# Expert weight halves of a hierarchical MoE block: one issuing queue or two

## The chip, the cores and the metric

The kernel runs on one core of one Trainium2 chip. The metric is the device time of one execution in microseconds (us). A kernel is timed in several executions, of which the median counts; one further execution is recorded by the profiler, and all rows below are from that one.

## What is computed

One layer of a streaming encoder over 256 tokens of width 2048, all in float32. The last part is the one that matters here, a mixture of 32 experts in 4 groups of 8. Each token takes the best group and in it the best two experts.

```
proj  = x @ w_in                                    # q, k, v of two head groups
x     = layer_norm(ALPHA * x + concat(rms_norm(attn_a), rms_norm(attn_b)) @ w_out)
gate  = top-1 group, top-2 experts of it, softmax weights      # (256, 4, 8), two entries a token
for gi in range(4):
    h = silu(einsum('td,edf->tef', x, w_gate[gi])) * einsum('td,edf->tef', x, w_up[gi])
    y = y + einsum('tef,efd->td', h * gate[:, gi, :, None], w_down[gi])
out   = layer_norm(ALPHA * x + y)
```

An expert has three matrices of 2048 x 512 float32 (gate, up, down), 4 MB each. All 32 experts are used by some token, so all 403 MB of their weights are read in every execution.

## The kernel before

The program is written engine by engine, with semaphores set and waited for by hand. Up to about 390 us it does the projections, the attention, the output projection, the first layer norm and the routing. From there to about 1317 us it goes through the experts, and a second layer norm and the store of the result end it.

**Experts and blocks.** The tokens of an expert are gathered in blocks of 32 slots. An expert has at least one block, and the routing decides how many: `nb` and the number `g0` of blocks before the expert are read from the small table `blocks` at run time. The five engines run the same loop, experts outside and blocks inside. On TensorE (PE) and on SyncE (SP) the loop over the experts is unrolled when the program is built; on ScalarE (ACT), VectorE (DVE) and GpSimd (POOL) it is a loop at run time (`Fori`). The inner loop over the blocks is a run-time loop on all that have it.

**One block on PE.** Gate matmuls in two halves and up matmuls in two halves (L1309, 16 matmuls each), then adding the previous block's result to its tokens (L1292), folding the partial sums (L1323), picking the next block's tokens (L1269), and last the down matmuls in two halves (L1356). After each of the six halves PE raises a semaphore: `gate_begun`, `gate_filled`, `up_begun`, `up_filled`, `y_begun`, `y_filled`. Each counts the blocks that have read that half.

**Where the weights lie.** Each matrix comes in two halves of 2 MB, so an expert has six halves j = 0 to 5: gate, gate, up, up, down, down. There are nine places in SBUF for them (`HALVES = 9`), eight in `ring` and one in `reg_v`. The halves of all experts are numbered k = 6 e + j, and half k goes into place k mod 9. So it may be fetched when half k - 9 has been read by the last block of its expert. That is the half with j - 3 of the expert before (j = 3, 4, 5) or with j + 3 of the expert two before (j = 0, 1, 2): the places of the gate halves and of the first up half go to the next expert's up half and down halves, the place of the second up half to the gate half j = 0 two experts on, and the places of the two down halves to j = 1 (second gate half) and j = 2 (first up half) two experts on.

**The queue.** SP issues all 192 halves, in the order of k, with one DMA each (L458). Ahead of each it waits until the half that lay in the place has been read by all blocks of its expert (L469 to L477; the count to wait for, `ends`, is read from `blocks` once per expert). The first nine halves are issued while the output projection and the layer norm still run. When a half has landed, its place's semaphore `half_landed` goes up, and PE waits for it ahead of the half's matmuls. After the last half SP fetches two rows for the second layer norm into freed places.

**ACT in a block.** It copies the gate result out of PSUM (L744), takes the exponential for the silu (L746), copies the next block's gathered tokens (L748), and after `y_filled` writes the block's scaled result `ye_hi` (L751).

**The second hardware queue.** ACT has a queue of its own (q10 in the profile; SP's is q1). Before the experts it is used for four small loads, among them the first layer norm's two rows (L702, L703), and for a swap of keys (L651, L652). During the experts it is empty.

Of the kernel before, what the change touches and what calls it, by code (L numbers as in the profile page):

```python
# [36 lines left out]
EXPERTS = GROUPS * EPG  # L37
# [8 lines left out]
HALVES = 2 * SLOTS + 1  # L46
# [3 lines left out]
EXPERT_HALVES = 6  # L50
# [10 lines left out]
BLOCKS = SEQ // BLOCK  # L61
# [25 lines left out]
def build(nc, x, w_in, rel_bias_a, sinks_b, gain_a, gain_b, w_out, ln1_g, ln1_b, w_group, b_group,  # L87
# [12 lines left out]
    with ctx:  # L100
        def sb(name, shape, dt=f32):
            return ctx.enter_context(nc.sbuf_tensor(name, shape, dt))

        def sem(name):
            return ctx.enter_context(nc.semaphore(name))
# [32 lines left out]
        blocks = sb("blocks", [1, 2 * EXPERTS], i32)  # L138
# [39 lines left out]
        half_ring = [ring[slot][:, h * UNIT // 2:(h + 1) * UNIT // 2] for slot in (3, 2, 0, 1) for h in range(2)]  # L178
# [13 lines left out]
        half_landed = [sem(f"half_landed{p}") for p in range(HALVES)]  # L192
# [94 lines left out]
        half_src = [v[:, :, h * UNIT // 2:(h + 1) * UNIT // 2] for v in (gate_v, up_v, down_v) for h in range(2)]  # L287
# [13 lines left out]
        def part_unit(i):  # L301

            if i < IN_PARTS:
                return IN_ORDER[i // PARTS], i % PARTS
            group, j = divmod(i - IN_PARTS, OUT_UNITS * PARTS // 2)
            return j // 2, group * 2 + j % 2
# [5 lines left out]
        def raw_part(i):  # L312

            return ring[i % PLACES // 2][:, place_cols(i, False)]
# [30 lines left out]
        def expert(e):  # L345

            return e // GROUPS + e % GROUPS * EPG

        def half_place(e, j):
            return (e * EXPERT_HALVES + j) % HALVES  # L350

        def half_count(e, j):

            return ((e * EXPERT_HALVES + j) // HALVES + 1) * 16

        def half_view(e, j, n):
            return half_ring[half_place(e, j)].rearrange("p (c n) -> p c n", n=n)

# [66 lines left out]
        @block.sync  # L425
        def _(sp):
            def x_half(half):
                cols = slice(half * D // 2, (half + 1) * D // 2)
                sp.dma_start(x_sb[:, :, cols], x_v[:, :, cols]).then_inc(x_landed[half], 16)

            x_half(0)
            for i in range(ALL_PARTS):
                u, q = part_unit(i)
                src = (win_v if i < IN_PARTS else wout_v)[:, q * PC:(q + 1) * PC, u * 512:(u + 1) * 512]
                if i == PARTS:
                    sp.wait_ge(ext_built, 1)
                    sp.dma_start(ext_dram.ap().rearrange("(a h) n -> h a n", a=2), ext_sb).then_inc(ext_stored, 16)
                if i >= PLACES:
                    sp.wait_ge(part_read, i - PLACES + 1)
                sp.dma_start(raw_part(i).rearrange("p (c n) -> p c n", n=512), src).then_inc(part_landed[i % PLACES], 16)  # L440
                if i == 0:
                    x_half(1)
                if i == 3 * PARTS:
                    sp.dma_start(sinks[:, :], sinks_b.broadcast_to([P, HEADS_A])).then_inc(consts_landed, 16)
                    sp.dma_start(gain_rows[0:8, :], gain_a[0].rearrange("(c p) -> c p", p=P)).then_inc(consts_landed, 16)
                    sp.dma_start(gain_rows[8:16, :], gain_b[0].rearrange("(c p) -> c p", p=P)).then_inc(consts_landed, 16)
                    sp.dma_start(w_route[:, :, 0:GROUPS], w_group[0].rearrange("(c p) n -> p c n", p=P)
                                  ).then_inc(consts_landed, 16)
                    sp.dma_start(w_route[:, :, GROUPS:], w_router[0].rearrange("(c p) n -> p c n", p=P)
                                  ).then_inc(consts_landed, 16)  # L450
                    sp.dma_start(b_route[:, 0:GROUPS], b_group.broadcast_to([P, GROUPS])).then_inc(consts_landed, 16)
                    sp.dma_start(b_route[:, GROUPS:], b_router.rearrange("l g e -> l (g e)").broadcast_to([P, EXPERTS])
                                  ).then_inc(consts_landed, 16)
                if i == IN_PARTS + PLACES - 1:
                    sp.dma_start(x_sb, x_v).then_inc(x_again, 16)

            def expert_half(e, j):
                sp.dma_start(half_ring[half_place(e, j)], half_src[j][expert(e)]  # L458
                             ).then_inc(half_landed[half_place(e, j)], 16)

            half_read = (gate_begun, gate_filled, up_begun, up_filled, y_begun, y_filled)
            ends = None
            for e in range(EXPERTS):
                for j in range(EXPERT_HALVES):
                    k = e * EXPERT_HALVES + j
                    if k < 2 * SLOTS:
                        sp.wait_ge(part_read, (44, 44, 47, 48, 49, 50, 52, 52)[k])
                    elif k < HALVES:
                        sp.wait_ge(x1_ready, OUT_UNITS)  # L469
                    else:  # L470
                        before_e, before_j = divmod(k - HALVES, EXPERT_HALVES)
                        if k == HALVES:
                            sp.wait_ge(blocks_ready, 1)
                        if before_j == 0:
                            ends = sp.value_load(blocks[0:1, EXPERTS + before_e + 1:EXPERTS + before_e + 2], min_val=1, max_val=64)
                        sp.wait_ge(half_read[before_j], ends)
                    expert_half(e, j)  # L477

            ends = sp.value_load(blocks[0:1, 2 * EXPERTS - 1:2 * EXPERTS], min_val=1, max_val=64)
            sp.wait_ge(up_filled, ends)
            sp.dma_start(ln2_gb[:, 0, :], ln2_g.broadcast_to([P, D])).then_inc(ln2_landed, 16)
            sp.dma_start(ln2_gb[:, 1, :], ln2_b.broadcast_to([P, D])).then_inc(ln2_landed, 16)

            for j in range(OUT_UNITS):
                cols = slice(j % 2 * D // 2, (j % 2 + 1) * D // 2)
                sp.wait_ge(y_final, j + 1)
                sp.dma_start(out_v[:, j // 2, cols], acc[:, j // 2, cols]).then_inc(out_stored, 16)
            sp.wait_ge(out_stored, 16 * OUT_UNITS)  # L490
# [123 lines left out]
        def _(act):  # L614
# [120 lines left out]
            act.wait_ge(blocks_ready, 1)  # L735
            act.wait_ge(xg_filled, 2)
            a.copy(xg, ps[:, 2, :]).then_inc(xg_ready, 1)
            with act.Fori(0, EXPERTS) as e:
                nb = act.value_load(blocks[0:1, bass.ds(e, 1)], min_val=1, max_val=BLOCKS)
                g0 = act.value_load(blocks[0:1, bass.ds(e + EXPERTS, 1)], min_val=0, max_val=64)  # L740
                with act.Fori(0, nb) as b:
                    n = g0 + b
                    act.wait_ge(gate_filled, n + 1)
                    a.copy(gu_turned[:, 0], ps[:, 0, :].rearrange("p (m c) -> p m c", c=FC)).then_inc(gate_sb, 1)  # L744
                    act.wait_ge(gateT_filled, n + 1)
                    a.activation(silu[:, 0, :], ps[:, 0, 0:P], ACT.Exp, scale=-1.0).then_inc(exp_ready, 1)  # L746
                    act.wait_ge(xg_filled, n + 3)
                    a.copy(xg, ps[:, 2, :]).then_inc(xg_ready, 1)  # L748
                    act.wait_ge(placeT_ready, n + 1)
                    act.wait_ge(y_filled, n + 1)  # L750
                    a.activation(ye_hi, ps[:, 1, :], ACT.Copy, scale=slot_gate).then_inc(ye_hi_ready, 1)  # L751


            a.activation(small[:, 48:49], ones[:, 0:1], ACT.Sqrt)
# [283 lines left out]
        def _(pe):  # L1038
# [256 lines left out]
            for e in range(EXPERTS):  # L1295
                nb = pe.value_load(blocks[0:1, e:e + 1], min_val=1, max_val=BLOCKS)
                g0 = pe.value_load(blocks[0:1, EXPERTS + e:EXPERTS + e + 1], min_val=0, max_val=64)
                with pe.Fori(0, nb) as b:
# [3 lines left out]
                    for m, begun, filled in ((0, gate_begun, gate_filled), (1, up_begun, up_filled)):  # L1302
                        pe.wait_ge(ye_split if m else xeT_ready, n + 1)
                        for h, read in ((0, begun), (1, filled)):
                            pe.wait_ge(half_landed[half_place(e, 2 * m + h)], half_count(e, 2 * m + h))
                            w = half_view(e, 2 * m + h, FE)
                            for c in range(2):
                                for q in range(QUARTERS):
                                    ins = p.matmul(ps[q * BLOCK:(q + 1) * BLOCK, m, :],  # L1309
                                                   xeT[:, 2 * h + c, q * BLOCK:(q + 1) * BLOCK], w[:, c * 4 + q, :],  # L1310
                                                   start=h == 0 and c == 0, stop=h == 1 and c == 1)
                            ins.then_inc(read, 1)
# [80 lines left out]
```

## Time and profile before

| | |
|---|---|
| median of three executions | 1341.56 us (1339.67 to 1342.14) |
| the profiled execution | 1339.0 us, its span 1337.3 us |
| mean granted clock of TensorE | 0.916 |
| busy share: PE, DVE, ACT, POOL | 81%, 42%, 23%, 12% |
| moved by DMA | 473.61 MB, mean 354 GB/s over the span |
| SP's queue q1, ACT's queue q10 | 465.96 MB, 2.38 MB |
| blocks in all (L744, once per block) | 37, for 32 experts |

The mean rate over the span is an average over stages with different limits: up to 390 us the engines are the limit, from 400 us on the DMA rate is nearly level but for one slice. So the table tells how much is moved, and the views by stretch of time tell what is waited for. PE's busy share says little in the expert stage, since its matmuls there come in bursts between landings.

### The profile page before, as it was taken

The page shows a single profiled execution, that of the slowest core. Times are in us where ns is not written, and L with a number is a line of the kernel's source. Part 1 is how long each engine was busy: PE and PEld are TensorE (multiplying, and loading weights), DVE is VectorE, ACT ScalarE, POOL GpSimd, SP SyncE. Part 2 cuts the span into 40 slices and gives each one's busy share as a digit, 9 for nine tenths or more (in the row PEclk, how much of TensorE's full clock was granted, in tenths as well). Part 3 has the DMA queues.
Part 4 walks back from the last instruction along what each step waited for, and adds up shares of the span by engine and source line. Part 5 has one row for each costly group of instructions (what it writes and reads, how often), then busy time and mean ns, then how long its engine had stood idle before and what let it go on. Part 6 is the DMA issues. An engine that isn't in the chain of part 4 may idle for free.

```text
span 1337.3 us, 21170 instructions
## 1 busy us (share of the span) xinstructions
PE 1078.8 (81%) x8127; PEld 585.3 (44%) x8127; DVE 556.9 (42%) x772; ACT 304.8 (23%) x512; POOL 161.8 (12%) x375
## 2 busy tenths in 40 slices
PE   7999999999869777668867987896777666669964
PEld 7998888778624232223322432242222222224421
DVE  5443455665625243323423542252233322225527
ACT  5333476874041010001100110110000000001112
POOL 2000023331011010100100110010001100001100
PEclk9999999999879888889988998798788988889987
DMA  9655554547929999999999999999999999995995
GB/s 348 195 192 190 182 165 166 200 146 299 395 109 428 426 429 427 427 428 426 428 427 428 427 428 427 426 429 427 427 427 428 427 427 428 427 428 253 422 429 218
DMA packets 63159, 473.61 MB, mean 354 GB/s; under 512 B 8880, under 2 KB 8944, under 8 KB 37744
## 3 DMA queue, kind: packets, MB, share of 16 engines
q1 hardware_dynamic: 61424, 465.96, 85.0%
q0 software_dynamic: 1152, 4.19, 0.9%
q10 hardware_dynamic: 512, 2.38, 0.5%
q8 instruction: 60, 0.98, 0.3%
q14 instruction: 11, 0.09, 0.0%
HBM read 470.11 MB, written 2.15 MB: 353 GB/s over the span
## 4 chain that ended last, share of the span: by engine, by line
DMA 51%; PE 45%; DVE 3%; ACT 1%; issue 0%; ACTq 0%; DVEq 0%; POOL 0%; POOLq 0%
DMA ring<-in_w_up 29%; DMA ring<-in_w_gate 21%; PE ps L1309 9%; PE ps L1054 7%; PE ps L1055 7%; PE ps L1056 7%; PE ps L1356 4%; PE ps L1269 2%; PE ps L1323 2%; PE ps L1292 1%; PE ps L1087 1%; PE ps L1045 1%; PE ps L1095 1%; PE ps L1232 1%; PE ps L1113 1%; PE ps L1275 1%
## 5 line engine op out<-in xcount | busy, mean ns | idle before, releaser
L1309 PE MATMUL ps<-ring,reg_q 128*32 128x512 f32 x2144 | 309.8, 711 | 188.9 <-DMA ring<-in_w_gate 97.2
L1309 PEld LDWEIGHTS ps<-ring,reg_q 128*32 128x32 f32 x2144 | 74.9, 119 | 406.7 <-issue 234.8
L985 DVE COPY reg_q<-ps 128x512 f32<-128x512 f32 x37 | 39.0, 1054 | 494.6 <-PE ps L1309 494.6
L791 DVE TENSOR_TENSOR ring_r<-ring,ring_r 128x2048 fp32r<-128x2048 f32 x52 | 119.3, 2307 | 45.4 <-ACT ring_r L635 45.1
L1054 PE MATMUL ps<-reg_t_r,ring_r 128*128 128x256 f32 x416 | 120.4, 289 | 1.4 <-DVE ring_r L791 1.4
L1055 PE MATMUL ps<-reg_x_r,ring_r 128*128 128x256 f32 x416 | 117.6, 283 | 0.0
L1056 PE MATMUL ps<-reg_t_r,ring_r 128*128 128x256 f32 x416 | 117.6, 283 | 0.0
L1356 PE MATMUL ps<-ring,work 128*32 128x512 f32 x1008 | 115.8, 595 | 1.1
L635 ACT CAST ring_r<-ring 128x2048 fp32r<-128x2048 f32 x52 | 98.1, 1902 | 31.5 <-DMA ring<-in_w_in 29.9
L599 POOL COPY pick_gate<-work 128x2 f32 x37 | 6.9, 187 | 714.0 <-PE ps L1341 714.0
L744 ACT COPY reg_q<-ps 128x512 f32<-128x512 f32 x37 | 38.9, 1050 | 234.3 <-PE ps L1309 234.3
L989 DVE TENSOR_TENSOR reg_x<-ps,reg_x 128x2048 f32<-128x2048 f32 x37 | 84.2, 2276 | 0.7
L1008 DVE TENSOR_TENSOR reg_x<-ps,reg_x 128x2048 f32<-128x2048 f32 x37 | 84.4, 2280 | 0.0
L746 ACT ACTIVATE work<-ps 128x128 f32<-128x128 f32 x37 | 10.3, 278 | 317.0 <-PE ps L1323 317.0
L1054 PEld LDWEIGHTS ps<-reg_t_r,ring_r 128*128 128x128 f32 x416 | 79.5, 191 | 6.3 <-issue 6.3
L1055 PEld LDWEIGHTS ps<-reg_x_r,ring_r 128*128 128x128 f32 x416 | 79.7, 192 | 0.0
L1056 PEld LDWEIGHTS ps<-reg_t_r,ring_r 128*128 128x128 f32 x416 | 79.6, 191 | 0.0
L1323 PE MATMUL ps<-fold,reg_q 128*128 128x32 f32 x592 | 79.6, 278 | 0.0
L1323 PEld LDWEIGHTS ps<-fold,reg_q 128*128 128x128 f32 x592 | 72.4, 193 | 15.6 <-issue 15.6
L1269 PE MATMUL ps<-reg_t,pick 128*32 128x512 f32 x608 | 74.8, 610 | 3.6 <-POOL pick L595 3.6
L751 ACT ACTIVATE reg_q_r<-ps,small 128x512 fp32r<-128x512 f32 x37 | 25.4, 687 | 218.4 <-PE ps L1356 218.4
L1292 PE MATMUL ps<-reg_q_r,w_route_r 32*128 32x512 f32 x608 | 60.3, 472 | 1.1 <-ACT reg_q_r L751 0.9
(198 smaller groups left out, 1311.3 us busy)
## 6 DMA issues: line engine op xcount, KB each, us to landing
ring<-in_w_gate SPq DMA_DIRECT2D x64, 2048.0 KB, 37.5
ring<-in_w_down SPq DMA_DIRECT2D x54, 2048.0 KB, 40.5
ring<-in_w_up SPq DMA_DIRECT2D x53, 2048.0 KB, 40.3
ring<-in_w_in SPq DMA_DIRECT2D x36, 1024.0 KB, 5.1
reg_v<-in_w_up SPq DMA_DIRECT2D x11, 2048.0 KB, 40.4
reg_v<-in_w_down SPq DMA_DIRECT2D x10, 2048.0 KB, 40.5
ring<-in_w_out SPq DMA_DIRECT2D x16, 1024.0 KB, 5.1
reg_v<-ext_dram POOLq DMA_DIRECT2D x8, 512.0 KB, 6.9
```

What stands on the lines that cost most here:

```text
L635: a.copy(hi_part(i), raw_part(i)).then_inc(part_hi, 1)
L791: v.tensor_tensor(lo_part(i), raw_part(i), hi_part(i).bitcast(f32), ALU.subtract).then_inc(part_split, 1)
L989: v.tensor_tensor(acc[:, 0, :], ps[:, 4:8, :].rearrange("p j f -> p (j f)"), acc[:, 0, :], ALU.add).then_inc(sum_added, 1)
L1008: v.tensor_tensor(acc[:, 1, :], ps[:, 4:8, :].rearrange("p j f -> p (j f)"), acc[:, 1, :], ALU.add).then_inc(sum_added, 1)
L1054: p.matmul(out_, fh, mh, start=first, stop=False)
L1055: p.matmul(out_, fh, ml, start=False, stop=False)
L1056: return p.matmul(out_, fl, mh, start=False, stop=last)
L1269: ins = p.matmul(ps[q * BLOCK:(q + 1) * BLOCK, 2, :], pick[:, t, :], x1p_by_step[:, q], start=t == 0, stop=t == TILES - 1)
L1292: ins = p.matmul(ps[:, bank + j, :], placeT[rows, t, :], y[rows, :], start=first, stop=not first)
L1309: ins = p.matmul(ps[q * BLOCK:(q + 1) * BLOCK, m, :], xeT[:, 2 * h + c, q * BLOCK:(q + 1) * BLOCK], w[:, c * 4 + q, :], start=h == 0 and c ...
L1323: ins = p.matmul(ps[:, bank, c * BLOCK:(c + 1) * BLOCK], gu[:, m, c * P:(c + 1) * P], fold[:, :], start=True, stop=True)
L1356: ins = p.matmul(ps[j * BLOCK:(j + 1) * BLOCK, 1, :], hT[:, 2 * h + c, :], wd[:, c, j * 512:(j + 1) * 512], start=h == 0 and c == 0, stop= ...
```

## The change

ScalarE issues the halves j = 1 and j = 2 from expert 2 on, those that go into the places of the two down halves: after the last block of expert e, behind `ye_hi`, it issues both for expert e + 2. It waits for nothing more than `y_filled`, which that block's `ye_hi` waits for already. SP passes these halves over and issues the other four of each expert, and all of the first nine halves, under the same waits as before. To have the places as constants, ACT's loop over the experts is unrolled like PE's. Which place a half goes into, which semaphore it raises and what PE waits for stay as they were.

```diff
+        def expert_half(queue, e, j):
+            queue.dma_start(half_ring[half_place(e, j)], half_src[j][expert(e)]
+                            ).then_inc(half_landed[half_place(e, j)], 16)
...
                         before_e, before_j = divmod(k - HALVES, EXPERT_HALVES)
+                        if before_j >= 4:
+                            continue
                         if k == HALVES:
                             sp.wait_ge(blocks_ready, 1)
                         if before_j == 0:
                             ends = sp.value_load(...)
                         sp.wait_ge(half_read[before_j], ends)
-                    expert_half(e, j)
+                    expert_half(sp, e, j)
...
-            with act.Fori(0, EXPERTS) as e:
-                nb = act.value_load(blocks[0:1, bass.ds(e, 1)], min_val=1, max_val=BLOCKS)
-                g0 = act.value_load(blocks[0:1, bass.ds(e + EXPERTS, 1)], min_val=0, max_val=64)
+            for e in range(EXPERTS):
+                nb = act.value_load(blocks[0:1, e:e + 1], min_val=1, max_val=BLOCKS)
+                g0 = act.value_load(blocks[0:1, EXPERTS + e:EXPERTS + e + 1], min_val=0, max_val=64)
                 with act.Fori(0, nb) as b:
...
                     a.activation(ye_hi, ps[:, 1, :], ACT.Copy, scale=slot_gate).then_inc(ye_hi_ready, 1)
+                for j in (4, 5):
+                    next_e, next_j = divmod(e * EXPERT_HALVES + j + HALVES, EXPERT_HALVES)
+                    if next_e < EXPERTS:
+                        expert_half(act, next_e, next_j)
```

## Rows read from the trace of the kernel before

**Rows 1.** The page: span; rate in 40 equal slices; chain that ended last, by line.

```profile
span 1337.3 us, 21170 instructions
...
GB/s 348 195 192 190 182 165 166 200 146 299 395 109 428 426 429 427 427 428 426 428 427 428 427 428 427 426 429 427 427 427 428 427 427 428 427 428 253 422 429 218
...
DMA ring<-in_w_up 29%; DMA ring<-in_w_gate 21%; PE ps L1309 9%; PE ps L1054 7%; PE ps L1055 7%; PE ps L1056 7%; PE ps L1356 4%; PE ps L1269 2%; PE ps L1323 2%; PE ps L1292 1%; PE ps L1087 1%; PE ps L1045 1%; PE ps L1095 1%; PE ps L1232 1%; PE ps L1113 1%; PE ps L1275 1%
```

**Rows 2.** Stretches: length, each engine's busy us (instructions), TensorE clock, DMA share, GB/s.

```profile
400.00:1218.00 818.00, 618.93 (x4888) 233.66 (x4884) 287.60 (x351) 81.63 (x127) 89.11 (x224) 0.89 1.01 427
...
1228.40:1238.50 10.10, 10.07 (x95) 4.82 (x95) 5.08 (x8) 1.51 (x3) 2.79 (x7) 1.00 0.15 44
```

**Rows 3.** Waits of SP's queue: who is waited for, us in total, times, longest.

```profile
SPq L458 <- PE ps L1309: 526.8, 123, 47.3
```

**Rows 4.** Line 458, SP's DMAs: ns of one issue, first and last start; landing.

```profile
L458 SPq DMA_DIRECT2D ring<-in_w_up x53: 327/328/337, 327.7 to 1269.8; - x53
...
DMA to landing us min/median/max: 7.2/40.2/43.6
```

**Rows 5.** The chain from 605 to 660 us: start, duration, what.

```profile
568.59 43.45 DMA ring<-in_w_up
...
612.08 1.92 PE ps L1309 x16
...
623.97 6.87 PE ps L1309 x64
```

**Rows 6.** Timeline of SP from 605 to 660 us, its first issue there.

```profile
625.74 0.33 SPq L458 DMA_DIRECT2D ring<-in_w_up  x1
```

**Rows 7.** The chain from 722 to 770 us.

```profile
689.07 40.47 DMA ring<-in_w_up
...
743.05 6.87 PE ps L1309 x64
```

**Rows 8.** The chain from 842 to 895 us.

```profile
807.61 40.91 DMA ring<-in_w_up
...
862.62 6.87 PE ps L1309 x64
```

**Rows 9.** The chain from 1195 to 1330 us.

```profile
1162.08 41.93 DMA ring<-in_w_up
...
1217.55 6.87 PE ps L1309 x64
...
1234.39 6.87 PE ps L1309 x64
...
1269.82 33.61 DMA ring<-in_w_up
...
1313.37 3.67 PE ps L1356 x32
```

**Rows 10.** Timeline of SP from 1160 to 1280 us, around its longest silence.

```profile
1187.96 48.52 SPq L458 DMA_DIRECT2D ring<-in_w_up  x2
```

**Rows 11.** DMA queues from 314 to 317 us: packets, MB, share of 16 engines.

```profile
q10 hardware_dynamic: 103, 0.71, 59.1%
q1 hardware_dynamic: 216, 0.44, 37.9%
```

**Rows 12.** DMA issues, 179 to 187 us: KB each, us to landing.

```profile
ring<-ring ACTq DMA_DIRECT2D x2, 128.0 KB, 5.6
```

**Rows 13.** DMA issues from 309 to 314 us, and line 440 over the whole span.

```profile
ring<-in_w_out SPq DMA_DIRECT2D x1, 1024.0 KB, 8.3
...
DMA to landing us min/median/max: 4.9/5.1/15.3
```

**Rows 14.** Timeline of ACT: two DMA issues at 309 us, and one block's last activation.

```profile
309.52 0.36 ACTq L702 DMA_DIRECT2D reg_v<-in_ln_g  x1
309.92 0.45 ACTq L703 DMA_DIRECT2D reg_v<-in_ln_b  x1
...
1010.39 0.69 ACT L751 ACTIVATE reg_q_r<-ps,small 128x512 fp32r<-128x512 f32 x1 [5.90 <-PE ps L1356]
```

**Rows 15.** DMA queues from 400 to 1220 us: the queue that loads instructions.

```profile
q8 instruction: 36, 0.59, 0.3%
```

More of the change, by code:

```diff
@@ L455, in _ @@
                     sp.dma_start(x_sb, x_v).then_inc(x_again, 16)
-            def expert_half(e, j):
-                sp.dma_start(half_ring[half_place(e, j)], half_src[j][expert(e)]
-                             ).then_inc(half_landed[half_place(e, j)], 16)
             half_read = (gate_begun, gate_filled, up_begun, up_filled, y_begun, y_filled)
```

## The prediction

> **What bounds the kernel now.** I read the slices of the page first. From slice 13 (400 us) on the rate is level at 426 to 429 GB/s, with one hole, slice 37 at 253 [rows 1]. The chain by line says the same: half of the span is DMA of expert weights [rows 1]. The stretches then tell how full the DMA engines are: from 400 to 1218 us their busy share is 1.01 at 427 GB/s while PE's matmuls cover 619 of 818 us, and from 1228.4 to 1238.5 us it is 0.15 at 44 GB/s while PE is busy throughout, at full clock [rows 2]. So the experts are bound by the DMA engines everywhere but in that hole, and what matters is whether the change makes them idle more or less.
>
> A half is 2.097 MB, so at 428 GB/s it takes 4.90 us, an expert of six 29.4 us, the same for whatever queue carries it. SP issues far ahead: a half lands 40.2 us after its issue in the median, which is eight halves of backlog, and in an idle queue 7.2 us after it, so 2.3 us pass before a half's own 4.9 us [rows 4]. Each issue costs SP 0.33 us [rows 4]; what SP spends its time on is waiting for PE to read a place free, up to 47.3 us at once [rows 3].
>
> The hole is that longest wait. SP is silent from 1188.3 us (the end of its issue at 1187.96) to 1236.15 (1187.96 + 48.52 - 0.33) [rows 10]. In the chain two whole blocks follow each other there with no DMA between, starting at 1217.55 and 1234.39, so a block of PE takes 16.84 us [rows 9]. This is expert 28, with three blocks: a place of it comes free only when its last block has read it, at 1234.39 + 1.77 us. There are 37 blocks for 32 experts; the two-block experts are seen in the same way, by a second block straight behind the first, at 623.97, 743.05 and 862.62 us [rows 5, 7, 8], which are experts 8, 12 and 16. There the first place is free 1.77 us into the second block (623.97 to 625.74) [rows 5, 6], and no hole follows, because of the backlog.
>
> **The change, part by part.** *Steady state.* ACT issues two halves (j = 1, 2 of expert e + 2) at the end of expert e. At that time SP's queue holds j = 0, 3, 4, 5 of expert e + 1 and j = 0 of e + 2. If the engines serve two queues packet by packet, both get half the rate, so ACT's two halves take 4 x 4.90 = 19.6 us and SP moves two in that time, then two more alone in 9.8 us. Six halves in 29.4 us, as before: with one block per expert the engines stay full, and the change costs and saves nothing. ACT's halves come one expert sooner than PE wants them, SP's come later.
>
> *What is lost is lead.* Before, halves land in the order of use. When the first block of an expert ends, its own six halves lie in six of the nine places and the last three belong to the next expert, in flight. After, two of those three (j = 1, 2 of the next expert) have landed already, ahead of the expert's own down halves, and only j = 0 is still to come. The bytes moved by the end of that block are the same, but the block ends two halves later in the stream, so 9.8 us of work for the engines are missing when PE next holds the places.
>
> From the landing of an expert's last up half, SP's queue alone is served: two down halves and the next gate half, 3 x 4.90 = 14.7 us, and then it is empty. From that landing to the end of the first block PE needs 623.97 - 612.04 = 11.9 us in expert 8 (568.59 + 43.45 = 612.04) [rows 5], 743.05 - 729.54 = 13.5 in 12 [rows 7], 862.62 - 848.52 = 14.1 in 16 [rows 8], and 1217.55 - 1204.01 = 13.5 in 28 [rows 9]. So 2.8, 1.2, 0.6 and 1.2 us of work are left when the next block begins. New bytes come 1.77 us (the first gate half read) + 2.3 us (start of a DMA in an idle queue) = 4.1 us after the last block begins.
>
> - Two-block experts: 4.1 - 2.8, 4.1 - 1.2 and 4.1 - 0.6 give holes of 1.3, 2.9 and 3.5 us, together 7.7 us. Before there were none: the next expert's third half was to land 14.7 + 9.8 us after the up half, 10 us past the end of the block.
> - Expert 28: the last block begins 16.84 us after the first has ended, so the hole is 16.84 + 4.1 - 1.2 = 19.7 us. The old one: half j = 2 of expert 29 landed five halves after 1204.01, at 1228.5, and new bytes came at 1236.15 + 2.3 = 1238.4: 10 us. The difference is 9.7 us, which is the two halves.
>
> Once such an expert's places come free, one every 1.72 us, SP's queue fills again within 5 us, and PE, with all at hand, runs at 16.8 us a block against 29.4, so the engines are full again and a hole is paid once, in full. Sum: 7.7 + 9.7 = +17.4 us.
>
> *The end.* The last halves come from SP alone, in order. The last up half lands at 1303.43 (1269.82 + 33.61), and PE's last down matmuls end at 1317.04 [rows 9]. With ACT's queue empty by then, that tail is as before, only later.
>
> *ACT.* Two issues cost 0.36 + 0.45 us, from those at 309 us [rows 14], behind an activation of 0.69 us [rows 14]. Its next duty is the copy of the next block's gate result, which PE needs at least 3.4 us for (half of the 6.87 us of L1309) [rows 9]; so 1.5 us stand in a wait of 3.4, and count nothing. Without that cover it would be 0.8 us for 30 experts, 24 us, but only where PE is the bound, which is the holes. That j = 1 is issued behind the second down half and `ye_hi`, some 3 us later than by SP, is covered by the backlog of four halves in SP's queue, 19.6 us.
>
> *The unrolled loop.* All instruction loads of the stage take 0.3% of the engines now [rows 15], 2.5 us in 818; ACT's share of new code is under a fifth of what PE has. I take 0, bounds 0 and +2.5. SP drops 60 issues of 0.33 us and 60 waits, off the path: 0.
>
> *The sharing.* The trace shows ACT's and SP's queue busy together only before the experts. From 314 to 317 us both moved, 59.1% and 37.9% of the engines [rows 11], though ACT's rows had been issued first, and SP's load beside them landed after 8.3 us against 5.1 [rows 13]: shared. At 180 us ACT's two small copies took 5.6 us to land beside one SP load [rows 12], as if they stood behind it. Bounds: strict order of issue gives back the order of before, 0; an even share +17.4. I take the even share, as the row with two loads from memory is the nearer. A larger share for ACT changes nothing, since its halves are in anyway before the expert's last up half. A share below a third makes them late. The Trainium skill ("DMA: Bandwidth & Descriptors", section "Queues, rings and completion order") says that each DMA engine takes turns between the queues that have work, a packet at a time. By that rule the sum would be the +17.4; by the copies at 180 us alone it would be 0.
>
> The profiled execution took 1339.0 us, 1.7 more than its span, so it would take 1356.4. It is 2.6 us under the median of the three, so I forecast 1358 for the median.
>
> **Rivals.** *A, order of issue.* The engines take DMAs in the order in which both queues handed them over. Then halves land as before, since ACT issues behind SP's backlog of that moment in any case, and nothing changes: 1341.6. For it: the copies at 180 us. Against: 314 to 317 us, where a later SP load moved bytes before the earlier ACT load was done. It decides the sign: as soon as ACT's two halves overtake the expert's own down halves, the lead is gone. The skill's section "Issuing engines are not separate DMA queues" of the same page says that issuing from several engines saves only the issuing time; taken as all that happens, that is this rival, as 60 x 0.33 us are off the path.
>
> *B, two streams at once cost rate.* Between 314 and 317 us the two queues kept the engines 97.0% busy, 3% under full [rows 11]. Over 19.6 us of 30 experts that is 0.03 x 588 = 18 us more: 1376. Against it: the packets there were of other sizes, and the level rate beside the instruction queue is not lowered.
>
> *C, two streams gain rate.* A second queue keeps the engines from pausing between DMAs. The stretch shows no pause, busy share 1.01 [rows 2], so there is little to gain. The price would have to be over 2% of the 900 us to make up for the lost lead: from 428 to over 436 GB/s. 1336 if it is 2.5%.
>
> *D, ACT's queue is starved.* With less than a third of the rate its two halves need over 29.4 us, come late, and PE waits in every expert. Each us late costs up to 30 on top of the forecast: 1373 at half a us.
>
> **How the numbers follow.** Forecast 70%, A 13%, B 7%, D 4%, C 6%. The forecast's own range: the holes of the two-block experts between 1.3 and 3.5 us each (4 to 10.5 in sum), 0 to 2.5 for the code, and 0 to 2.6 for the profiled execution against the median: +13.7 on 1339.0 to +22.7 on 1341.6, so 1353 to 1364. This alone holds 70%, so the range reaches down to A (1340) and up to 1366. A measurement of this kernel tells 0.2%, 2.7 us, from no change. Slower: 70 + 7 + 4 = 81%; same: 12 of A's 13%; faster: C and the rest, 7%.
>
> **What would show it.** After: q10 carries 60 halves, 126 MB, in the expert stage. ACT's halves land about 12 (j = 1) and 22 us (j = 2) after issue. The rate by stretch is 427 GB/s but for four holes: three of 1 to 4 us behind the first blocks of experts 8, 12 and 16, and one near 20 us in expert 28. PE's waits move to the first gate half and the second up half, and the waits for j = 1 and 2 go. A landing time near 25 us or more for both of ACT's halves with one hole of 10 us would mean A. The forecast is wrong if the holes don't grow, or if the rate between them differs from 427 GB/s.

## The result, and the profile after

The changed kernel takes 1360.41 us in the median (1357.89 to 1365.31) against 1340.62 us before: ratio 1.0153, 95% interval 1.0121 to 1.0184. So it is slower by some 20 us. The profiled execution takes 1360.17 us with a span of 1358.5, 21.2 us over the span before. The page has the change in two places, the queues and the rate by slice (40 slices of 34.0 us):

```profile
span 1358.5 us, 21040 instructions
...
GB/s 346 193 186 188 200 148 156 217 125 360 362 151 429 426 428 426 428 428 372 427 428 428 372 429 426 369 428 427 427 428 426 429 427 428 427 426 170 415 426 211
...
q1 hardware_dynamic: 52784, 340.13, 61.6%
q10 hardware_dynamic: 9152, 128.21, 22.3%
```

ACT's queue q10 now carries 128.2 MB, the 60 halves and the little it had. The rate between the holes is the old one, 426 to 429 GB/s, against 427 in [rows 2]. But where the slices of [rows 1] had one hole, there are four: 372, 372, 369 and 170.

The holes stand behind the blocks named ahead of the run. In the chain (start, duration, what), which has the landing of the last down half, that half's matmuls (left out here) and then the block that follows, each of the experts 8, 12, 16 and 28 now looks so:

```profile
582.97 48.07 DMA reg_v<-in_w_down
...
634.41 6.87 PE ps L1317 x64
...
708.08 44.36 DMA ring<-in_w_down
...
756.13 7.29 PE ps L1317 x64
...
828.65 45.91 DMA ring<-in_w_down
...
878.25 7.67 PE ps L1317 x64
...
1187.19 46.63 DMA ring<-in_w_down
...
1237.51 7.24 PE ps L1317 x64
...
1254.71 6.87 PE ps L1317 x64
```

And SP's timeline (start, duration, issue) has the first issue into a place of that expert:

```profile
636.20 0.33 SPq L357 DMA_DIRECT2D ring<-in_w_up  x1
...
758.34 0.33 SPq L357 DMA_DIRECT2D ring<-in_w_up  x1
...
880.84 0.33 SPq L357 DMA_DIRECT2D ring<-in_w_up  x1
...
1256.48 0.33 SPq L357 DMA_DIRECT2D ring<-in_w_up  x1
```

Read them together, reckoning by landings as the prediction does. In expert 8 the last down half lands at 582.97 + 48.07 = 631.04 us. Only one half is still to come by then (the next expert's j = 0), 4.9 us of work, until 635.9. SP's next issue is at 636.20, and its half lands 7.1 us after that, 2.3 us more than the 4.9 us of its bytes, so it counts from 638.5: a hole of 2.6 us. In the same way 752.44 + 4.9 and 758.34 + 2.3 give 3.3 us for expert 12, and 874.56 and 880.84 give 4.1 for expert 16 (there the half landed 0.4 us later still). In expert 28, 1233.82 + 4.9 = 1238.7 and 1256.48 + 2.3 = 1258.8 make 20.1 us. The sum is 30.1 us against the one hole of 10.0 before [rows 9, 10]: +20.1.

The stretches (length, busy us and instructions of PE, PEld, DVE, ACT and POOL, PE clock, DMA share, GB/s) show what the holes are, behind a stretch of experts with one block:

```profile
440.00:620.00 180.00, 129.78 (x985) 46.81 (x977) 58.26 (x71) 16.64 (x26) 16.63 (x42) 0.83 1.01 427
...
635.90:638.40 2.50, 2.50 (x28) 0.72 (x24) 0.12 (x1) 0.48 (x1) 0.00 (x0) 1.00 0.58 164
757.40:760.70 3.30, 3.30 (x39) 0.89 (x32) 0.33 (x1) 0.64 (x1) 0.00 (x0) 1.00 0.51 149
879.50:883.60 4.10, 4.10 (x41) 1.08 (x36) 0.35 (x1) 1.04 (x1) 0.00 (x0) 0.97 0.46 136
1238.70:1258.80 20.10, 20.07 (x191) 8.21 (x183) 9.38 (x12) 3.23 (x5) 2.77 (x7) 1.00 0.08 24
```

With two queues the DMA engines are as full as with one (1.01, 427 GB/s). In the long hole they all but stand still for 20.1 us (0.08) while PE works without a pause at full clock: SP can't issue, because every place is either held by expert 28 or filled with halves of expert 29 that came early.

In the three short stretches the DMA engines are still busy about half the time (0.58, 0.51, 0.46), so the edges by landings are not those of a standstill. They run dry gradually: in the kernel before, the rate falls from 442 GB/s in the microsecond from 1218 us to 66 in the one from 1227. And the first packets of SP's four issues above show 0.9 us after the issue, not 2.3. The loss can also be counted by bytes. Against 427 GB/s the slices of 372, 372 and 369 lack 4.4, 4.4 and 4.6 us of work, and those of 170 and 415 lack 21.4, together 34.8 us; the slices of 253 and 422 before [rows 1] lack 14.0. That is +20.8. Both counts give nearly the same total, but they share it out differently: 10.0 us in the short holes and 10.1 in the long one by landings, 13.4 and 7.4 by bytes.

The last microsecond is at the end. The chain ends so:

```profile
1278.46 40.31 DMA ring<-in_w_gate
...
1318.91 9.31 PE ps L1317 x64
...
1334.55 3.67 PE ps L1364 x32
```

The last expert's first gate half lands at 1318.78 us and PE then needs 19.4 us for a whole block, to 1338.22. The last down half has landed at 1333.46 by then, so PE ends 4.8 us behind it, where it ended 3.8 behind it before. With the holes by landings, 20.1 + 1.0 = 21.1 of the 21.2 us.

The landing times of the issues (KB each, median us from issue to landing) tell how the two queues were served:

```profile
ring<-in_w_down SPq DMA_DIRECT2D x54, 2048.0 KB, 40.8
ring<-in_w_gate SPq DMA_DIRECT2D x34, 2048.0 KB, 45.6
ring<-in_w_up SPq DMA_DIRECT2D x33, 2048.0 KB, 32.9
ring<-in_w_gate ACTq DMA_DIRECT2D x30, 2048.0 KB, 15.0
ring<-in_w_up ACTq DMA_DIRECT2D x20, 2048.0 KB, 24.6
```

ACT issues its second half 0.4 us after its first, and by these rows it takes 9.6 us more to land. So it lands some 10 us after the first, about twice 4.9. The queues' own packets (packets, MB, share of 16 engines) show an even share, here from 611 to 617 us, when both carry halves:

```profile
q10 hardware_dynamic: 79, 1.29, 51.1%
q1 hardware_dynamic: 79, 1.21, 47.4%
```

And ACT's halves land 15 to 25 us after issue while SP's, issued earlier, take 33 to 46: they are overtaken.

### The profile page after: what moved, and what is told of

It is laid out like the page before. It is cut to its first block, busy times and chain, and to the rows that moved or that the text cites. A ratio compares the mean times of both kernels' runs of the same rounds, so it can differ in the third digit from the quotient of the medians.

```text
span 1358.5 us, 21040 instructions
## 1 busy us (share of the span) xinstructions
PE 1085.0 (80%) x8127; PEld 586.6 (43%) x8127; DVE 554.6 (41%) x772; ACT 305.7 (23%) x511; POOL 163.4 (12%) x375
## 4 chain that ended last, share of the span: by engine, by line
DMA 52%; PE 43%; DVE 3%; ACT 1%; issue 0%; ACTq 0%; DVEq 0%; another core or an unknown queue 0%; POOL 0%; POOLq 0%
DMA ring<-in_w_gate 27%; DMA ring<-in_w_down 14%; PE ps L1317 11%; PE ps L1062 7%; DMA ring<-in_w_up 7%; PE ps L1064 7%; PE ps L1063 7%; DMA reg_v<-in_w_down 4%; PE ps L1364 3%; PE ps L1277 1%; PE ps L1331 1%; PE ps L1095 1%; PE ps L1300 1%; PE ps L1103 1%; PE ps L1240 1%; PE ps L1053 1%
## 5 line engine op out<-in xcount | busy, mean ns | idle before, releaser
L1317 PE MATMUL ps<-ring,reg_q 128*32 128x512 f32 x2144 | 281.1, 670 | 96.6 <-DMA ring<-in_w_gate 51.2
L1364 PE MATMUL ps<-ring,work 128*32 128x512 f32 x1008 | 153.5, 742 | 92.5 <-DMA ring<-in_w_down 91.8
L1317 PEld LDWEIGHTS ps<-ring,reg_q 128*32 128x32 f32 x2144 | 79.8, 122 | 308.4 <-issue 265.5
L1019 DVE SCALAR_TENSOR_TENSOR reg_q_r<-ps,small,reg_q_r 128x512 fp32r<-128x512 f32 x37 | 27.8, 751 | 231.3 <-ACT reg_q_r L754 231.3
L1364 PEld LDWEIGHTS ps<-ring,work 128*32 128x32 f32 x1008 | 34.8, 123 | 173.2 <-issue 90.7
## 6 DMA issues: line engine op xcount, KB each, us to landing
ring<-in_w_up ACTq DMA_DIRECT2D x20, 2048.0 KB, 24.6
```

The lines of the kernel that those rows point to most:

```text
L1317: ins = p.matmul(ps[q * BLOCK:(q + 1) * BLOCK, m, :], xeT[:, 2 * h + c, q * BLOCK:(q + 1) * BLOCK], w[:, c * 4 + q, :], start=h == 0 and c ...
L1364: ins = p.matmul(ps[j * BLOCK:(j + 1) * BLOCK, 1, :], hT[:, 2 * h + c, :], wd[:, c, j * 512:(j + 1) * 512], start=h == 0 and c == 0, stop= ...
```

## The experiments

The theory to test: ACT's two halves overtake the expert's own last halves, land an expert early and hold places; the cost is lead, paid as holes behind experts of several blocks. I call it the lead theory. Its rivals: the unrolled loop and the later issue cost the time; or the second queue does, by each half that goes through it.

**e1: one queue, all else as in the change.** ACT's loop stays unrolled and issues nothing, SP issues all halves and waits for `y_filled` where it waited for `y_begun`.

```diff
-                        if before_j >= 4:
-                            continue
...
-                        sp.wait_ge(half_read[before_j], ends)
+                        sp.wait_ge(y_filled if before_j == 4 else half_read[before_j], ends)
...
-                for j in (4, 5):
-                    ...
-                        expert_half(act, next_e, next_j)
```

> SP issues all halves again, ACT's loop stays unrolled, and SP waits for y_filled (not y_begun) for the place of the first down half, so both come as late as ACT's did. Lead theory (ACT's two halves overtake the expert's own last halves and hold places idle; the cost is the holes behind experts of several blocks): nothing of the 20 us is left, ratio to before 0.999 to 1.001, one hole of 10 us in expert 28. Rival 'code and lateness' (the unrolled loop's instruction loads, or the later issue, cost the 20 us): ratio 1.015.

Measured: 1340.39 against 1339.49 us in the medians, ratio 1.0001 (0.9988 to 1.0013). The stretch of its hole is back at 10.0 us:

```profile
1230.70:1240.70 10.00, 9.97 (x98) 4.79 (x94) 5.12 (x8) 1.41 (x3) 2.77 (x7) 1.00 0.13 31
```

So the unrolled loop and the later issue cost nothing beyond the interval, some 1.7 us either way; the loss of 20 hangs on what goes through ACT's queue.

**e2 and e3: one block per expert, with one queue and with two.** Both kernels with every expert cut to one block:

```diff
-            v.tensor_scalar(cnt_col[0:EXPERTS, 1, 0:1], cnt_col[0:EXPERTS, 0, 0:1], 1.0, None, ALU.add)...
+            v.tensor_scalar(cnt_col[0:EXPERTS, 1, 0:1], cnt_col[0:EXPERTS, 0, 0:1], 0.0, 1.0, ALU.mult, ALU.add)...
```

> The kernel before with every expert cut to one block (slots beyond the first 32 of an expert are left out), one queue. Both theories: the hole of expert 28 is gone, the engines are full from 400 us to the last half, so about 10 us under before: 1329 to 1332 us, ratio 0.992.

> The changed kernel with every expert cut to one block in the same way. Lead theory: without experts of several blocks no lead is needed, so the same as the one-queue kernel with one block (1329 to 1332 us) plus about 1 us at the end, where the last gate half comes late: difference 0 to 2 us. Rival 'the second queue costs' (rate, start or issue time, 21 us on 60 halves, 0.35 us each): 20 us above it, about 1350 us.

Measured: 1327.86 us with one queue (ratio 0.9909, 0.9888 to 0.9929) and 1328.13 with two (0.9909, 0.9892 to 0.9925). The stretch from 410 to 1295 us of the one, then of the other:

```profile
410.00:1295.00 885.00, 636.73 (x4700) 224.91 (x4696) 271.85 (x333) 79.07 (x122) 83.13 (x210) 0.85 1.01 427
```

```profile
410.00:1295.00 885.00, 622.99 (x4713) 225.86 (x4716) 273.15 (x334) 80.87 (x122) 84.69 (x212) 0.84 1.01 427
```

Both stream at 427 GB/s without a hole, and the medians with 60 halves through the second queue and with none are 0.3 us apart, not 20, where the executions of either kernel spread over 3 to 4.5 us. So the second queue has no price of its own that shows; the price needs experts of several blocks. Both are about 1 us under the lower end that I had put.

**e4: one half through ACT's queue.** ACT issues only j = 2.

```diff
-                        if before_j >= 4:
+                        if before_j == 5:
...
-                for j in (4, 5):
+                for j in (5,):
```

> ACT issues only j = 2 (the place of the second down half), SP the other five. Lead theory: one half of lead is lost, 4.9 us; the hole of expert 28 is 15 us instead of 10 (20 with two halves), and behind experts 8, 12 and 16 about 6 us of work are left against 4.1 needed, so no hole there: +5 us, 1345 to 1347. Rival 'each half through ACT's queue costs 0.35 us': 30 halves, +10 us.

Measured: ratio 1.0022 (1.0012 to 1.0032), +3.0 us. The only hole to speak of is in expert 28, of 13.6 us in place of 10.0:

```profile
1229.80:1243.40 13.60, 13.57 (x126) 6.38 (x129) 8.17 (x11) 2.54 (x4) 2.77 (x7) 1.00 0.12 37
```

That the short holes are gone and that the long one sets the time is as the lead theory has it; the size, 3.6 us for a half of 4.9, is under what I expected, and the time is below the 1345 to 1347 forecast. Counted by bytes, from slices of 422, 244 and 398 GB/s, the loss grows by 3.0 us. The trace has the rest: the first block of expert 28 ends 2.1 us after its last down half has landed here (1222.09 and 1219.99) and 3.8 us after it before (1217.55 and 1213.79), so 1.7 us come back at that place.

**e5: ACT issues an expert later.** Both halves still go through ACT's queue, but those of expert e + 1 are issued once the gate of expert e's first block is done.

```diff
+                if 0 < e < EXPERTS - 1:
+                    act.wait_ge(gate_filled, g0 + 1)
+                    expert_half(act, e + 1, 1)
+                    expert_half(act, e + 1, 2)
                 with act.Fori(0, nb) as b:
...
-                for j in (4, 5):
-                    ...
-                        expert_half(act, next_e, next_j)
```

> As the changed kernel, both halves through ACT's queue, but ACT issues those of expert e + 1 only after the gate of expert e's first block (gate_filled), not at the end of expert e - 1: some 15 us later. The same 60 halves go through ACT's queue. Lead theory: at the end of a first block one of the two has hardly begun or is just landing, so about half of the lead comes back: the hole of expert 28 is 13 to 16 us, none behind experts 8, 12 and 16, +3 to +7 us on before. Rival 'each half through ACT's queue costs 0.35 us': +20 us as in the changed kernel.

Measured: 1342.35 us, ratio 1.0012 (1.0000 to 1.0025), +1.7 us, under the +3 to +7 expected, with executions from 1339.04 to 1348.27. The profile was of the longest execution, with a hole of about 16 us, which left open whether the hole makes the time. So once more:

> The kernel of e5 again, for a profile of an execution nearer to its median of 1342.35 us (the first profile was of its longest, 1348.27). Lead theory: the hole of expert 28 is as much longer than 10 us as the execution is longer than before, so 11 to 13 us at 1342. Rival: the hole is 16 us again and the time was made up elsewhere.

Measured: 1343.50 against 1339.88 us, ratio 1.0031 (1.0016 to 1.0047), +3.6 us, and the profile is of an execution of 1341.73 us, with this hole:

```profile
1229.50:1242.20 12.70, 12.67 (x119) 5.95 (x122) 7.92 (x11) 1.92 (x4) 2.77 (x7) 1.00 0.09 22
```

So the same bytes through the same queue, issued at another time, cost 2 to 4 us instead of 20. The hole is 12.7 us at 1341.7 and about 16 at 1348.3: it varies from execution to execution and the time goes with it. But these two executions lie 6.6 us apart and their holes only some 3.3, so half of that difference stays unexplained. Of the 3.3 us, 1.5 are the last 16 down matmuls ahead of the hole, 1.92 us in the one execution and 3.41 in the other. Behind experts 8, 12 and 16 the rate dips to no less than 416 GB/s in a slice.

**e7: less of PE's work behind the up halves.** If lead at the end of a block is what counts, then the time from the up half's landing to that end counts as well. On one queue, as before, PE's loop over gate (m = 0) and up (m = 1) gets:

```diff
                         pe.wait_ge(ye_split if m else xeT_ready, n + 1)
+                        if m:
+                            pe.wait_ge(sum_added, n * 2 + 2)
+                            scatter(0, ye_hi, 4, True)
+                            scatter(0, ye_lo, 4, False).then_inc(sum_filled, 1)
+                            pe.wait_ge(picked, n + 2)
+                            select()
+                            folded(0, 0, gate_sb, gateT_filled)
...
```

The same lines are gone behind the up halves, and VectorE copies the up result behind the silu instead of ahead of it.

> One queue, as in the kernel before, but PE adds the previous block's first result (L1292, first eight), picks the next block's tokens (L1269) and folds the gate ahead of the up halves instead of behind them, where it waits for landings anyway, and VectorE's order follows. Lead theory: a first block ends up to 1.9 us sooner after its up half has landed (13.5 us now; the last down half, 9.8 us after the up half, plus its matmuls, 1.8 us at full clock and 3.6 at the lower, becomes the bound), so the hole of expert 28 and the end are each 0 to 1.9 us shorter: 0 to 4 us under before. Rival 'only the DMA rate counts': no change.

Measured: ratio 0.9996 (0.9987 to 1.0005), no change, which is what the rival had forecast and the edge of what the lead theory had. The end did get shorter: PE's last down matmuls end at 1317.70 us, 2.0 behind the last landing at 1315.68, in place of 3.8. But the hole of expert 28 got longer, 10.7 us (1230.4 to 1241.1) in place of 10.0, and the chain shows two things behind that:

```profile
1215.80 3.61 PE ps L1354 x16
1219.41 3.44 PE ps L1323 x32
...
1230.02 1.05 DVE reg_q L995
...
1236.95 3.43 PE ps L1323 x32
```

The last 16 down matmuls took 3.61 us after PE had waited for their half, where they take 1.8 at full clock, so expert 28's first block ends no sooner after the down half's landing (3.7 us) than before. And PE now waits for VectorE's copy of the up result (1.05 us): the block is 17.5 us long (1219.41 to 1236.95) in place of 16.84, which PE pays wherever it is the bound. So 0.7 us of hole stand against 1.8 us at the end, and what is left is within the noise; e7 alone does not tell the two theories apart.

**e8: the picking stays where it covers the copy.** Only the first adding and the fold of the gate move ahead, the fold between the two up halves; VectorE's order is that of e7:

```diff
                         for h, read in ((0, begun), (1, filled)):
+                            if m and h:
+                                folded(0, 0, gate_sb, gateT_filled)
...
                             ins.then_inc(read, 1)
+                    pe.wait_ge(picked, n + 2)
+                    select()
                     pe.wait_ge(sum_added, n * 2 + 3)
```

> As e7, but picking the next block's tokens (L1269) stays behind the up halves, where it covers VectorE's copy of the up result, and the gate is folded between the two up halves; only adding the previous block's first result and that fold move ahead. The block should be back at 16.84 us. Lead theory: the hole of expert 28 stays at 10 us (the first block's end is set by the last down half's landing and matmuls at the lower clock), the end is 1.8 us shorter as in e7: 1 to 2 us under before, ratio 0.9985 to 0.9993. Rival 'only the DMA rate counts': 1.000.

Measured: 1337.27 against 1339.88 us, ratio 0.9976 (0.9966 to 0.9986), more than I expected and faster than both kernels. The hole, expected to stay at 10 us, is 8.3, and the last block ends 2.1 us behind the last landing (1315.36 and 1313.3):

```profile
1230.20:1238.50 8.30, 8.27 (x80) 3.05 (x79) 3.93 (x4) 1.24 (x2) 2.33 (x6) 1.00 0.16 41
```

```profile
1217.49 3.43 PE ps L1322 x32
...
1234.46 3.43 PE ps L1322 x32
...
1270.17 33.34 DMA ring<-in_w_up
...
1311.69 3.67 PE ps L1355 x32
```

The block is 16.97 us, near the old 16.84. Expert 28's first block ends at 1217.49, 2.0 us after its last down half (1215.53): the down matmuls run through without a wait and at full clock (3.64 us for both halves). So the hole is 1.7 us shorter and the end too, 3.4 us together, against 2.6 to 3.2 measured. "Only the DMA rate counts" falls: from 400 to 1218 us the rate is 427 GB/s as before, and the time went with the lead.

## Why the prediction was right, and where it was not

**Right: the bound, the mechanism, the places.** The rate between holes is 427 GB/s with both kernels, so steady state costs nothing (e3). Even sharing, lost lead, three new short holes and the one of expert 28 grown from 10 to 20 us: all four stand where the prediction had put them, and by its own way of reckoning they grow by 20.1 us in sum against 17.4. Order of issue (A) is out, since ACT's halves overtake and the issuing engine decides over 20 us; B and C are out with the rate unchanged in e2 and e3; D with an even share. The Trainium skill ("DMA: Bandwidth & Descriptors", section "Queues, rings and completion order") has the engines take turns between queues a packet at a time, and the trace agrees with it: 79 packets of each queue between 611 and 617 us.

**Right: the edits put at nothing.** The unrolled loop, the later issue, ACT's two issues and SP's dropped ones: e1 measures 1.0001 for the first two, and the others are in e3's 0.3 us.

**Wrong: "from the landing of an expert's last up half, SP's queue alone is served".** ACT's halves show their first packets 3.4 us after issue and then share the engines with SP's for some 21 us, so the sharing falls on the expert's down halves, not ahead of them. PE's timeline in expert 8 has it:

```profile
606.72 8.71 PE L1317 MATMUL ps<-ring,reg_q 128*32 128x512 f32 x64 [1.34 <-DMA ring<-in_w_gate]
...
623.23 3.20 PE L1364 MATMUL ps<-ring,work 128*32 128x512 f32 x16 [1.49 <-DMA ring<-in_w_down]
631.08 3.33 PE L1364 MATMUL ps<-reg_v,work 128*32 128x512 f32 x16 [4.66 <-DMA reg_v<-in_w_down]
```

The gate and up halves go through without a wait between them, and the two down halves land 7.9 us apart (623.1 and 631.04), not 4.9. So the block's end isn't the up half's landing + 11.9 to 14.1 us as in [rows 5, 7, 8, 9], but the last down half's landing + 3.4 to 3.7. What is left for the engines then is 1.5 us in expert 8 and 1.2 in 12, 16 and 28, against the 2.8, 1.2, 0.6 and 1.2 of the prediction: a wrong way to numbers that are nearly the same, which is luck.

**Mis-sized: the short holes.** They were put at 7.7 us and measured 10.0. Of the 2.3 us between, 1.3 are expert 8's, by the step above, of which expert 16 gives back 0.6. Another 1.3 us lie in the time until the first gate half of the next block is read. The prediction took 1.77 us for it from the kernel before; here SP's issues come 1.79, 2.21 and 2.59 us after the blocks' starts (636.20 - 634.41, 758.34 - 756.13, 880.84 - 878.25). In experts 12 and 16 PE's granted clock is below full there, after last down matmuls at 0.50 behind a wait for their half:

```profile
756.13:758.40 2.27, 2.27 (x20) 0.54 (x16) 0.75 (x1) 0.69 (x1) 0.00 (x0) 0.84 0.02 7
...
878.25:880.90 2.65, 2.65 (x21) 0.56 (x16) 0.75 (x1) 0.69 (x1) 0.00 (x0) 0.72 0.06 25
```

The rest is the later landing in expert 16, 0.4 us.

**Partly wrong: PE's waits.** The prediction moved them to the first gate half and the second up half. The larger part, 111.5 us, went to the down halves; 44.0 are left for the gate halves. From 440 to 1200 us (who, for what: us in total, times, longest) they are:

```profile
PE ps L1364 <- DMA ring<-in_w_down: 79.7, 31, 5.3
...
PE ps L1317 <- DMA ring<-in_w_gate: 44.0, 19, 6.7
...
PE ps L1364 <- DMA reg_v<-in_w_down: 31.8, 8, 6.1
```

**Mis-sized: ACT's landing times,** 15.0 and 24.6 us against 12 and 22. The prediction counted 2.3 us ahead of a half's own time, as on SP's empty queue, where the first packets show after 0.9 us; ACT's come 2.5 us later than that, which is most of the 3.

**Wrong: "that tail is as before, only later".** The last expert's first gate half now comes after ACT's two, PE begins its block only then, and the end is 1.0 us longer.

The nearness of 1360 to the 1358 forecast is in part owed to the step from the profiled execution to the median. From profile to profile the span grew by 21.2 us where the sum had 17.4; the holes, 2.7 us more than the sum, and the end, 1.0, make the difference. And a range from 1340 to 1366 would have held no change as well; its own part, 1353 to 1364, holds the result too.

## What to carry to other kernels

Fair sharing of the link does not make an overtaking transfer free: where buffers are taken in a fixed order, what lands ahead of its turn holds a place that the next transfer needs. Look then at the moments when the consumer holds its buffers for long, and count the bytes still in flight there; with uniform work (e2, e3) nothing showed. To shorten such a hole, shorten the consumer's time from the last landing to its next release, and only by work that isn't itself the cover of something else (e7, e8).

## What the runs showed of the hardware

Two queues of ScalarE and SyncE with equal transfers of 2 MB share the engines evenly, 79 packets each from 611 to 617 us, some 10 us a half against 4.9 alone, and the sum stays at 427 GB/s. The first packets of a DMA on ACT's queue show 3.3 to 3.5 us after its issue, in all 22 of its 30 pairs of halves that found that queue empty and SP's at work, against 0.9 us on SP's queue when both were empty (the four issues behind the holes); no run here shows what takes these 2.5 us. And the granted clock decides what a short wait costs. These are the last down matmuls of expert 28's first block in e7, behind a wait of 2.7 us, and those of e8, behind none:

```profile
1215.80:1219.40 3.60, 3.60 (x20) 1.02 (x24) 0.00 (x0) 0.00 (x0) 0.00 (x0) 0.53 0.99 423
```

```profile
1213.90:1217.40 3.50, 3.50 (x36) 1.05 (x40) 2.85 (x2) 0.00 (x0) 1.66 (x5) 1.00 1.00 426
```

At a granted 0.53, near the lower of the two levels (1.2 of 2.4 GHz), 16 matmuls take 3.6 us; at 1.00 some 32 do.
